# A 96-byte tile ahead of the weight ring becomes a 4-byte tile behind it

### What is the reference?

```python
x = x + 0.5 * m[2] * swiglu(modulate(x, norm_g[l, 0], m[0], m[1]), ffn1_wi[l], ffn1_wo[l])   # six such, 1024 -> 5632, 2816 -> 1024
y, yc = mixer_ab(h, hc, ...)          # in-projection by w_in, window attention + gated linear attention, w_out
y = pool_mixer(h, w_pool[o], pool_scale[o])
x = x + gt2 * hybrid_mixer(h, w_in[l], ...)   # second block: in-projection by w_in_2, mLSTM + dilated attention, w_out_2

def rmsnorm(x, g):
    y = x32 * lax.rsqrt(jnp.mean(x32 * x32, axis=-1, keepdims=True) + RMS_EPS)
```

### Which lines change?

`ROOT` gets one column instead of 24 and is allocated behind `R6` instead of ahead of the ring. The one instruction that writes it names the whole tile instead of its first column; it wrote one column before, and does so now. The instructions of every engine stand in the same order as before, with the same waits.

```diff
             act.wait_ge(*self.before)
-            act.e.activation(P.ROOT[:, 0:1], P.EPSC[0:6, :], ACT.Sqrt).then_inc(self.root.sem, 1)
+            act.e.activation(P.ROOT[:, :], P.EPSC[0:6, :], ACT.Sqrt).then_inc(self.root.sem, 1)
...
         self.SC = self.sb(ctx, "SC", [128, 8, 3], F32)
-        self.ROOT, self.rooted = self.sb(ctx, "ROOT", [6, 24], F32), NONE
         self.ring_at = nc.sbuf_base
...
         self.R6 = self.sb(ctx, "R6", [6, 256], F32)
+        self.ROOT, self.rooted = self.sb(ctx, "ROOT", [6, 1], F32), NONE
         self.SEL6 = self.sb(ctx, "SEL6", [6, 6, 128], F32)
```

### Where does the old version spend its time?

One profiled execution on the slowest core, in us unless ns is written; L12 is line 12 of the kernel. 1 busy time (PEld: TensorE's weight loads), 2 busy tenths in 40 slices (PEclk: granted clock), 3 DMA queues, 4 the chain that ended last, 5 costly groups with the idle time before them and its releaser, 6 DMA issues.

```text
span 3620.7 us, 37191 instructions
## 1 busy us (share of the span) xinstructions
PE 3399.7 (94%) x15231; PEld 2697.3 (74%) x15242; DVE 1889.2 (52%) x2458; ACT 1016.2 (28%) x1454; POOL 10.8 (0%) x24
## 2 busy tenths in 40 slices
PE   8999999899988999999996999979999989789998
PEld 7778888786766788778884788768887755367886
DVE  6755554624235554556647555465655533454444
ACT  3211222326213222222223222232223333232222
POOL 0000000000000000000000000000000000000000
PEclk9999999995568999999997999989999968789999
DMA  5433332120002443245531443325552200022321
GB/s 201 140 105 105 114 126 88 51 70 2 1 1 82 150 141 122 88 136 190 198 128 45 139 147 123 105 95 180 178 169 83 82 31 0 0 82 88 99 93 59
DMA packets 101572, 365.21 MB, mean 101 GB/s; under 512 B 11202, under 2 KB 12482, under 8 KB 101148
## 3 DMA queue, kind: packets, MB, share of 16 engines
q1 hardware_dynamic: 100300, 357.94, 29.8%
q0 software_dynamic: 1104, 4.90, 0.4%
HBM read 360.70 MB, written 2.10 MB: 100 GB/s over the span
## 4 chain that ended last, share of the span: by engine, by line
PE 91%; DVE 6%; ACT 2%; issue 1%; another core or an unknown queue 0%; DMA 0%; POOL 0%; SPq 0%; DVEq 0%; ACTq 0%; POOLq 0%
PE ps L167 23%; PE ps L169 23%; PE ps L168 23%; PE ps L171 4%; PE ps L304 2%; PE ps L172 2%; PE ps L1312 1%; PE ps L1217 1%; PE ps L2301 1%; PE ps L1266 1%; PE ps L2365 1%; PE ps L1222 1%; PE ps L280 1%; DVE WL L159 1%; PE ps L443 1%
## 5 line engine op out<-in xcount | busy, mean ns | idle before, releaser
L167 PE MATMUL ps<-HH,WH 128*128 128x512 f32 x2464 | 978.4, 397 | 21.8 <-DVE HL L507 20.3
L169 PE MATMUL ps<-HH,WL 128*128 128x512 f32 x2464 | 966.9, 392 | 0.0
L168 PE MATMUL ps<-HL,WH 128*128 128x512 f32 x2464 | 966.7, 392 | 0.0
L154 ACT ACTIVATE WH<-RAW 128x1024 fp32r<-128x1024 f32 x456 | 457.1, 1047 | 599.2 <-PE ps L169 428.9
L159 DVE TENSOR_TENSOR WL<-RAW,WH 128x1024 fp32r<-128x1024 f32 x456 | 538.4, 1220 | 92.4 <-ACT WH L154 92.3
L167 PEld LDWEIGHTS ps<-HH,WH 128*128 128x128 f32 x2464 | 467.3, 190 | 126.8 <-issue 27.3
L169 PEld LDWEIGHTS ps<-HH,WL 128*128 128x128 f32 x2464 | 466.6, 189 | 101.2
L168 PEld LDWEIGHTS ps<-HL,WH 128*128 128x128 f32 x2464 | 467.6, 190 | 99.2 <-issue 3.1
L758 DVE SCALAR_TENSOR_TENSOR XT<-ps,DER,XT 128x512 f32<-128x512 f32 x512 | 343.6, 682 | 299.7 <-PE ps L169 282.9
L167 PE MATMUL ps<-GH,WH 128*128 128x512 f32 x1056 | 418.0, 396 | 22.7 <-DVE XT L758 17.9
L168 PE MATMUL ps<-GL,WH 128*128 128x512 f32 x1056 | 415.3, 393 | 0.0
(11 more groups left out here) (290 smaller groups left out, 2808.2 us busy)
## 6 DMA issues: line engine op xcount, KB each, us to landing
RAW<-in_ffn_wi SPq DMA_DIRECT2D x176, 512.0 KB, 4.6
RAW<-in_w_mod SPq DMA_DIRECT2D x144, 512.0 KB, 4.6
RAW<-in_ffn_wo SPq DMA_DIRECT2D x88, 512.0 KB, 4.6
RAW<-in_w_gu SPq DMA_DIRECT2D x88, 512.0 KB, 4.4
RAW<-in_w_ada SPq DMA_DIRECT2D x72, 512.0 KB, 4.6
RAW<-in_w_in SPq DMA_DIRECT2D x44, 512.0 KB, 3.6
RAW<-in_w_down SPq DMA_DIRECT2D x44, 512.0 KB, 4.4
RAW<-in_w_out SPq DMA_DIRECT2D x16, 512.0 KB, 3.5
```

What stands on the lines that cost most here:

```text
L154: act.e.activation(u.hi, u.ld.view, ACT.Copy).then_inc(u.hi_done.sem, 1)
L167: pe.e.matmul(out, wh, x[0], start=first, stop=False)
L168: pe.e.matmul(out, wh, x[1], start=False, stop=False)
L169: m = pe.e.matmul(out, wl, x[0], start=False, stop=last)
```

### What were the times without the change?

| tile | start before | remainder |
|---|---|---|
| RAW | 41,088 | 0 |
| ROOT (24 columns, 96 bytes) | 71,712 | 32 |
| WH, the ring's first (`ring_at`) | 71,808 | 0 |
| WL | 92,288 | 0 |
| SQ, SA, R6 | 112,768, 118,912, 121,984 | 0 |
| SEL6 | 123,008 | 0 |
| HH, HL of a feed-forward | 134,272, 150,656 | 0 |
| GH, GL, HC, GC, MH, ML, MIX, ACC | behind these, in multiples of 64 | 0 |
| PT of the window attention | 216,128 | 0 |
| HH, HL, TMP of the hybrid in-projection | 188,576, 204,960, 221,344 | 32 |
| PT of the dilated attention | 217,120 | 32 |

### What was expected?

TensorE's pace was taken to bound the kernel: 10,344 matmuls x 6.7 ns = 69.3 us, other terms 0, giving 3691 us, 1.9% slower; the forecast's own range was 3680 to 3704, the overall range 3615 to 3705.

### Did it help?

The kernel now needs 1.6% more time.

The changed kernel took 3680.13 us (median of 4 executions, 3679.21 to 3680.26) against 3621.8 us before: 1.0163 times as long, with a 95% interval of 1.0145 to 1.018, 58.3 us more. The forecast was 3691 us, slower by 69 us.

What follows compares the result with a forecast made beforehand.

Steps and rivals of the forecast that it cites:

- The bound: Whole kernel: TensorE is busy 94% of the span and 91% of the chain, so a later end comes from its pace.
- the high end: Dense fp32r matmuls: a stationary tile at remainder 32 costs as much as a moving one, 6.7 ns per matmul.
- the low one: Stationary start costs nothing: eight loads of PT take 0.97 us at remainder 0 and 32, in plain float32.
- The price per matmul: 512-column matmuls with a moving tile at remainder 0: 6.7 ns on each of 10,344, 69.3 us.
- The first feed-forward: First layer's feed-forward: its 512-column matmuls counted at the full 6.7 ns, despite uneven distances behind 256-column ones.
- The pairs of `HC` and `GC`: 600 matmuls on HC and GC: between 0 and 4.0 us, taken as 0 since their distances are uneven already.
- rival C: Stationary start free for most; hybrid stage, first-layer distances and HC and GC gain 10.8 us together: 3611 us, chance 6%.
- The hybrid stage: Hybrid in-projection, 600 matmuls with both operands at 32: between a gain and a loss of 4.0 us, taken as 0.
- A: Rival: the stationary tile's start does not matter and moving tiles keep their remainder by 64; 3621 us, chance 27%.
- B: Rival: cost goes with bytes read, so a load pays 1.7 ns per matmul, 17.6 us; 3639 us, chance 15%.
- D: Rival: the moving tiles' 64-byte move costs a second 6.7 ns per matmul; 3760 us, chance 7%.

Runs made afterwards that it cites:

- the ring's move alone: Against the kernel before, ROOT keeps 24 columns but goes behind R6, so the ring starts 96 bytes lower and the stage tiles stay: 3685.31 us, ratio 1.019.
- the run that made those even: WL, HL, GL and ML start 32 bytes later, so each matmul streams a tile at an even distance from the one loaded beside it: 3668.05 us, ratio 1.0128.

### Why was the prediction right, and which terms of its sum were off?

**The bound.** TensorE was the place to look, and nothing else moved: its chain share is 91% before and after, the fillers kept their times. This was right.

**Where the evidence was.** The hybrid in-projection did show what a start costs, and the cost did apply to the stationary side. The step that chose the high end over the low one rested on the sentence that stationary 32 and moving 0 is the same shift as the reverse. The experiments bear out that the shift of one operand against the other is what counts, but by 256 bytes and not by 64. By 256 the two shifts are not the same: stationary 32 with moving tiles left alone is a distance of 224, the hybrid stage's is 32. The change has a distance of 32 because the stage tiles went down by 64 as well, which the forecast counted as nothing. That the price was met so closely is in part luck of this kind: 32, 96, 192 and 224 all cost 6.5 ns, but 16 costs 4.8, 64 costs 2.0 in most stretches and 4 costs 10.7.

**The price per matmul** was 6.7 ns and is 6.5 (233.3 less 226.8). On 10,344 matmuls that is 2.1 us.

**The first feed-forward** was counted with 1584 matmuls at the full price, 10.6 us, and lost 6.2 by the windows. Its matmuls were at 228.8 ns before, not at 226.6, since those behind the 256-column ones are slower. They ended at 233.2 like all others, so they paid 4.5 ns each, 7.1 us, where 6.5 ns would make 10.3. The 456 of the first mixer's in-projection, with the same pairs among them, were at 228.5 and paid 4.8, another 0.8 us less. The prediction saw the uneven distances and didn't take them out of the sum. This is the largest of the misses, 4.0 us with both.

**The pairs of `HC` and `GC`** were put at 0 between 0 and a loss of 4.0 us. Those of `HC` gained. Eight of them in a row, up to the first `HH` matmul, before the change and then after it:

```profile
408.19 0.39 PE L171 MATMUL ps<-HC,WH 128*128 128x512 f32 x1
...
411.00 0.40 PE L167 MATMUL ps<-HH,WH 128*128 128x512 f32 x1
...
411.99 0.40 PE L171 MATMUL ps<-HC,WH 128*128 128x512 f32 x1
...
414.77 0.39 PE L167 MATMUL ps<-HH,WH 128*128 128x512 f32 x1
```

2.81 us became 2.78, which is 351.3 and 347.5 ns a pair; over all pairs it is 351.2 and 347.8, and 424 x 3.4 ns = 1.4 us. The 176 pairs of `GC`, which come in threes for the most part, gained nothing: 1051 ns for three, before and after. A gain lay outside the bounds of the forecast; only rival C had it.

**The hybrid stage** was put at 0, with 227, 233 and 240 ns as what it could show. It showed 229.1, a gain of 600 x 4.0 = 2.4 us by the pace; the length of the stage, 470.6 against 470.8 us, doesn't show it, as its out-projection lost 192 x 6.4 = 1.2 us and the rest is spread. The prediction had both operands at 32 and hence a difference of 0, but it left out that the moving tiles had gone down by 64 and the stationary ones by 96 from places that already differed by 32, so that by 256 they are 64 apart. The remainder by 64 was the wrong measure.

Together: 69.3 less 2.1, 4.0, 1.4 and 2.4 is 59.4 us, against 58.3 measured. The first mixer would by its paces have lost about 3 us and kept its length within its spread; the pool mixer was 1.0 us longer (47.7 and 48.7), within its spread as well (46.7 to 48.7).

**The rivals.** A is out (226.6 ns would have stayed), and so is B: 1.7 ns per matmul against 6.5. D, that the 64-byte move counts as well, is true as a fact (2 ns alone) and false as a sum: with the ring's move it is not added, since a distance of 32 costs the same 6.5 ns as one of 96. The change is even 5 us faster than the ring's move alone. That lies in the first two stages, which are 622.1 and 481.8 us with the ring's move alone and 619.2 and 479.4 in the change:

```profile
54.50:676.60 622.10, 596.85 (x2824) 493.41 (x2825) 370.05 (x531) 145.88 (x227) 2.27 (x4) 0.97 0.32 105
676.60:1158.40 481.80, 456.25 (x2270) 340.01 (x2270) 184.86 (x323) 161.35 (x268) 2.53 (x5) 0.73 0.10 30
```

Each of the later feed-forwards agrees within 0.2 us. The first two stages are those with the pairs, which take 350.4 ns (`HC`) and 1060 ns for three (`GC`) there, against 347.8 and 1051; that explains some 1.6 of the 5 us, and the rest is open. The argument against D, that a border every 64 bytes would explain 6.7 ns by one more step, is refuted by the table. Of C's gains two are seen, 2.4 us in the hybrid stage by its pace and 1.4 us on `HC`, 3.8 of the 10.8 us, but the stationary start isn't free. The plain float32 matmuls were blind to the effect, as the forecast took them to be: by the starts of the tiles, `TMP` lies 32 bytes off its stationary tile `PR` by 256 and `MIX` 0, and both take 592 ns.

**The pages.** The runs show that the pace depends on where the stationary tiles lie: the ring's move alone costs 65 us. The Trainium skill's "TensorE: Matmul & The Clock Gate" (Part 2, step by step) has two independent SBUF read ports, so that a load doesn't take bandwidth from the running matmul; by this, which was rival A's rule, the ring's move would cost nothing, and the measurement decides against it. The Trainium skill's "SBUF — State Buffer" (Specifications) has 16-byte cachelines; by this a move by a multiple of 16 would cost nothing. Distances of 16, 32, 48 and 128 bytes are all multiples of 16, and cost 4.8 to 6.5 ns.

**What stays open.** What makes the distance count. That two reads get into each other's way is an inference from it, and no run shows it directly. The load beside a matmul alone it is not (the run that made those even), and a matmul's own two operands alone don't fit the three distances. Why 4 bytes cost 10.7 ns and 64 bytes 2.0, and in some stretches 6.5, has no explanation here. Nor is it shown that plain float32 matmuls never pay; none of the stages that use them changed its length beyond its spread.

### What carries over to other kernels?

Where TensorE streams fp32r tiles back to back, allocate the tiles for weights and for activations so that they start at the same remainder by 256 bytes, and keep every stride a multiple of 256; a small tile in between (4 or 96 bytes here) moves all that follow. When an edit looks harmless, list the starts of all tiles before and after, and compare start to start in the timeline: a pace 3% slower doesn't show in busy shares, which were 94% both times. And check that a control stage keeps its old number before reading the rest of a grid.

### What did the runs show of the hardware that was not expected?

The pace of 512-column fp32r matmuls at a granted clock of 1.00 is between 226.8 and 237.5 ns, 4.7% apart, when nothing but the distance of their operands modulo 256 bytes is changed. Stages with the same distance agree within about 1 ns, except at 64 bytes: there a stretch runs at 229.0 or at 233.3 ns, and changed its pace only at a pause. Alternating matmuls of 512 and 256 columns follow another curve: in rows of eight pairs 351.2 ns a pair at 0 and 347.8 at 32, in rows of three pairs 1051 ns for three at both.
